# Rope's rotated half by a permutation matmul on the evacuated projection, in an 8-core hybrid attention block on Trainium2

## The chip, the cores and the metric

The kernel runs on one Trainium2 chip, on all 8 cores. Every core has one of the 8 batch rows (a sequence of 2048 tokens of width 1024) and the whole set of weights; the cores exchange nothing. The metric is the time of one execution on the device, in microseconds (us), and it is that of the slowest core. Engines are named as in the profile: PE is TensorE (matmuls), PEld its weight loads, DVE is VectorE, ACT is ScalarE, POOL is GpSimd, SP is SyncE, which here only issues DMAs.

## The reference

One decoder block with two branches: multi-head latent attention (8 heads) and chunked gated linear attention, merged by sigmoid gates. The change touches the rotary embedding of the first branch only:

```python
def apply_rope(x, cos, sin):
    half = MLA_ROPE // 2                      # 16
    x1 = x[..., :half].astype(jnp.float32)
    x2 = x[..., half:].astype(jnp.float32)
    return jnp.concatenate([x1 * cos - x2 * sin, x2 * cos + x1 * sin], axis=-1).astype(x.dtype)
...
        q = (rmsnorm(c_q, g_q[l]) @ w_uq[l]).reshape(B, S, MLA_HEADS, MLA_QK)
        q = jnp.concatenate([q[..., :MLA_NOPE], apply_rope(q[..., MLA_NOPE:], cos, sin)], axis=-1)
...
        k_rope = apply_rope(k_r[:, :, None, :], cos, sin)
```

Each head's query has 64 plain and 32 rotary entries; the key's 32 rotary entries are shared by all heads. Rope is x * cos + rot(x) * sin, where rot(x) swaps the two halves of 16 and changes the sign of one.

## The kernel before, in words

Activations are kept transposed: features on partitions, tokens along the free dimension, in four chunks c = 0 to 3 of 512 tokens. The program is one straight list for each engine, in the order in which the Python code emits it; an engine works its list strictly in order and waits on semaphores that `Prog.op` derives from the buffers an instruction reads and writes. So a waiting instruction holds up all that was emitted behind it on its engine. The 8 PSUM banks are named by number, and reading or writing a bank orders engines against each other.

The stages on each core, with their times in the profiled execution:

1. Constants, loads, first rmsnorm and transposes (to about 70 us). DVE and POOL build small constants (lines 300 to 310). They all belong to one buffer, `cst`, so that each waits for the one before it, across engines too. Behind them in POOL's list stand 16 memsets of the rope frequencies (line 391), then the casting DMAs of the weights. SP's list has three loads of x and of g_in, then pos (which waits for those memsets), g_q, g_kv, and then the rest of x.
2. Preparation (70 to 82.7 us): DVE scales the weight blocks and builds the rotated copies `wkrot` (line 509) and `wuqrot` (lines 562 and 563), then copies the transposed cos and sin tables out of PSUM (`rope_tail`).
3. `phase1a` (line 514, about 83 to 170 us): for each chunk 40 matmuls of the latent projections, 8 matmuls for the key's rotary part k_r into bank 4 and 8 with the rotated weights into bank 5, then rope on DVE; at the end of each chunk two or three pieces of the first head (below).
4. `attention` (line 644, about 170 to 417 us): for each of 8 heads 40 steps. A step n issues the score matmul S(n) into one of three banks and its exponential on ACT, and behind it the matmul PV(n - 2). When a chunk's last PV is out, ACT takes Ln and Exp of the row sums (the division), and DVE multiplies them into `oT`. After every third step (positions 2, 5, 8, ..., 29 of a head) one of ten pieces that prepare the next head is put between S(n) and PV(n - 2): q(0), k(0), q(1), k(1), v(0), q(2), k(2), q(3), k(3), v(1), called q0, k0 and so on here. The last head has no pieces.
5. The second branch, the projections and the output (from 417 us), which the change does not touch.

A piece q(c) (line 598) before: three matmuls into bank 0 or 7 (96 rows: 64 plain, 32 rotary), three with `wuqrot` into bank 1, an evacuation of the 64 plain rows to `qT` (ACT for the first head, DVE for the others), and on DVE the product with cos, the product with sin, and their sum. A piece k(c) (line 613): two matmuls into bank 0 for even c, 1 for odd c, an evacuation and a copy of the rotary rows, both on DVE. So k1 and k3 write the bank from which DVE reads the product with sin of q1 and q3, and k0 and k2 the one from which it reads the product with cos of q0 and q2. A piece v (line 623) has 16 small matmuls into bank 0 or 1 and one evacuation on DVE.

Of the kernel before, what the change touches and what calls it, by code (L numbers as in the profile page):

```python
# [6 lines left out]
F32 = mybir.dt.float32  # L7
BF16 = mybir.dt.bfloat16
I32 = mybir.dt.int32
AF = mybir.ActivationFunctionType  # L10
ALU = mybir.AluOpType
# [173 lines left out]
def MM(out, lhsT, rhs, start=True, stop=True):  # L185
    return lambda e: e.matmul(out, lhsT=lhsT, rhs=rhs, start=start, stop=stop)  # L186
# [6 lines left out]
def ACTV(out, in_, func, **kw):  # L193
    return lambda e: e.activation(out=out, in_=in_, func=func, **kw)  # L194


def TT(out, in0, in1, op):
    return lambda e: e.tensor_tensor(out=out, in0=in0, in1=in1, op=op)  # L198


def TS(out, in0, s1, op0, s2=None, op1=None):
    if op1 is None:
        return lambda e: e.tensor_scalar(out=out, in0=in0, scalar1=s1, scalar2=None, op0=op0)  # L203
    return lambda e: e.tensor_scalar(out=out, in0=in0, scalar1=s1, scalar2=s2, op0=op0, op1=op1)  # L204
# [6 lines left out]
def CP(out, in_):  # L211
    return lambda e: e.tensor_copy(out=out, in_=in_)  # L212


def MS(ap, v):
    return lambda e: e.memset(ap, v)  # L216


def r3(ap, a):
    return ap.rearrange("p (a b) -> p a b", a=a)  # L220


def build_program():
# [23 lines left out]
    P = Prog(nc)  # L247
    A = Arena(nc, 210000)
    psum = nc.alloc_psum_tensor("psum", [128, 4096], F32)
    psum_b = psum.bitcast(BF16)  # L250
    PB = [Buf(f"ps{i}", excl=True) for i in range(8)]
# [19 lines left out]
    def bank(i):  # L271
        return psum[:, i * 512:(i + 1) * 512]
# [10 lines left out]
    mask01 = A.tile(BF16, 128)  # L283
    iota_i = A.tile(I32, 128)
    eps_t = A.tile(F32, 1)
    mhalf = A.tile(F32, 2)
    lnq_t = A.tile(F32, 1)
    junk = A.tile(BF16, D)
    junk_b = Buf("junk")
    cst = Buf("consts")  # L290
# [14 lines left out]
    P.op("dve", TS(maskb, iota_i, 0, ALU.is_lt, -30000.0, ALU.mult), reads=[cst], writes=[cst])  # L305
    P.op("dve", TS(mask01, iota_i, 0, ALU.is_ge), reads=[cst], writes=[cst])
    P.op("pool", MS(ones_b, 1.0), writes=[cst])
    P.op("pool", MS(eps_t, EPS), writes=[cst])
    P.op("pool", MS(mhalf, -0.5), writes=[cst])
    P.op("pool", MS(lnq_t, math.log(128.0 ** -0.5)), writes=[cst])  # L310
# [26 lines left out]
    def proj_fns(lhs_of_kc, m_rows, c, pb):  # L337
        return [MM(bank(pb)[0:m_rows, :], lhs_of_kc(kc), hT[:, kc, c * 512:(c + 1) * 512], start=(kc == 0), stop=(kc == 7))
                for kc in range(8)]

    def hTc(c):
        return hT_b[4 * c:4 * c + 4]
# [5 lines left out]
    cqT = r3(A.tile(BF16, 3 * S), 3)  # L348
    ckvT = r3(A.tile(BF16, 2 * S), 2)
    cq_b = [Buf(f"cq{c}") for c in range(NC4)]  # L350
# [6 lines left out]
    sq_b = [Buf(f"sq{i}") for i in range(4)]  # L357
    rtmp = [A.tile(F32, 512) for _ in range(4)]
    rtmp_b = [Buf(f"rt{i}") for i in range(4)]
    wkrot = r3(A.tile(BF16, 8 * 32), 8)  # L360
    wkrot_b = Buf("wkrot")

    wuq = r3(A.tile(BF16, 3 * 768), 3)
    wuqrot = A.tile(BF16, 3 * 8 * 96).rearrange("p (k h e) -> p k h e", k=3, h=8)
    wukv = r3(A.tile(BF16, 2 * 1024), 2)
    wuq_b, wuqrot_b, wukv_b = Buf("wuq"), Buf("wuqrot"), Buf("wukv")
    gq_t = A.tile(F32, 3)
    gkv_t = A.tile(F32, 2)
    m_rope = A.mark()
# [131 lines left out]
    W1A = {}  # L501
# [4 lines left out]
        w2, w2b = stream(win_d, 512, 160)  # L506
        W1A.update(w0=w0, w0b=w0b, w1=w1, w1b=w1b, w2=w2, w2b=w2b)

    def wkrot_prep():
        w2, w2b = W1A["w2"], W1A["w2b"]  # L510
        P.op("dve", TS(wkrot[:, :, 0:16], w2[:, :, 144:160], -1.0, ALU.mult), reads=[w2b], writes=[wkrot_b])
        P.op("dve", CP(wkrot[:, :, 16:32], w2[:, :, 128:144]), reads=[w2b], writes=[wkrot_b])

    def phase1a(after_chunk):
        w0, w0b, w1, w1b, w2, w2b = (W1A[k] for k in ("w0", "w0b", "w1", "w1b", "w2", "w2b"))
        for c in range(NC4):
            latent_norm(cqT, cq_b, 3, 384.0, [(w0, w0b, 0), (w0, w0b, 128), (w1, w1b, 0)], c)
            latent_norm(ckvT, ckv_b, 2, 256.0, [(w1, w1b, 128), (w2, w2b, 0)], c)
            P.op("pe", proj_fns(lambda kc: w2[:, kc, 128:160], 32, c, 4), reads=[w2b] + hTc(c), writes=[PB[4]])
            P.op("pe", proj_fns(lambda kc: wkrot[:, kc, :], 32, c, 5), reads=[wkrot_b] + hTc(c), writes=[PB[5]])  # L520
            sl = slice(c * 512, (c + 1) * 512)
            P.op("dve", TT(ktmp[0][0:32, :], bank(4)[0:32, :], cos2T[:, sl], ALU.mult), reads=[PB[4], rope_b], writes=[ktmp_b])
            P.op("dve", TT(ktmp[1][0:32, :], bank(5)[0:32, :], sin2T[:, sl], ALU.mult), reads=[PB[5], rope_b], writes=[ktmp_b])
            P.op("dve", TT(krope[0:32, sl], ktmp[0][0:32, :], ktmp[1][0:32, :], ALU.add), reads=[ktmp_b], writes=[krope_b[c]])
            ln_tick(flush=True)
            after_chunk(c)
# [14 lines left out]
    for hf in range(2):  # L541
        load_block(k3(wukv_d)[:, :, hf * 512:(hf + 1) * 512], 2, 512, wukv[:, :, hf * 512:(hf + 1) * 512], wukv_b, sem=f"d_wukv{hf}")
        wsc.append(lambda hf=hf: P.op("dve", TT(wukv[:, :, hf * 512:(hf + 1) * 512], wukv[:, :, hf * 512:(hf + 1) * 512],
                                                gkv_t.unsqueeze(2).to_broadcast([128, 2, 512]), ALU.mult), reads=[gsm], writes=[wukv_b]))
    P.op("pool", MS(wuqrot.rearrange("p k h e -> p (k h e)"), 0.0), writes=[wuqrot_b])
    for i in range(NT + 2):
        if i < NT:
            p0_A(i)
# [6 lines left out]
                rope_items.pop(0)()  # L555
    while rope_items:
        rope_items.pop(0)()
    wkrot_prep()
    while wsc:
        wsc.pop(0)()  # L560
    wuq4 = wuq.rearrange("p k (h e) -> p k h e", h=8)
    P.op("dve", TS(wuqrot[:, :, :, 64:80], wuq4[:, :, :, 80:96], -1.0, ALU.mult), reads=[wuq_b], writes=[wuqrot_b])
    P.op("dve", CP(wuqrot[:, :, :, 80:96], wuq4[:, :, :, 64:80]), reads=[wuq_b], writes=[wuqrot_b])
    for f_ in rope_tail:
        f_()
    tap("hT", hT)
# [8 lines left out]
    qT = [A.tile(BF16, S) for _ in range(2)]  # L575
    kT = [A.tile(BF16, S) for _ in range(2)]
    vaug = [r3(A.tile(BF16, NT * 128), NT) for _ in range(2)]
    qT_b = [[Buf(f"q{i}_{c}") for c in range(NC4)] for i in range(2)]
# [15 lines left out]
    def phase2_pieces(h):  # L594
        i = h % 2
        pieces = []

        def q_piece(c):
            def f():
                sl = slice(c * 512, (c + 1) * 512)  # L600
                ba = (0, 7)[c % 2]
                P.op("pe", [MM(bank(ba)[0:96, :], wuq[:, kc, h * 96:(h + 1) * 96], cqT[:, kc, sl], start=(kc == 0), stop=(kc == 2)) for kc in range(3)],
                     reads=[wuq_b, cq_b[c]], writes=[PB[ba]])
                P.op("pe", [MM(bank(1)[0:96, :], wuqrot[:, kc, h, :], cqT[:, kc, sl], start=(kc == 0), stop=(kc == 2)) for kc in range(3)],
                     reads=[wuqrot_b, cq_b[c]], writes=[PB[1]])
                P.op("act" if h == 0 else "dve", (ACTV(qT[i][0:64, sl], bank(ba)[0:64, :], AF.Copy) if h == 0 else CP(qT[i][0:64, sl], bank(ba)[0:64, :])), reads=[PB[ba]], writes=[qT_b[i][c]])
                i0, i1 = (c % 2) * 2, (c % 2) * 2 + 1
                P.op("dve", TT(ropet[i0][64:96, :], bank(ba)[64:96, :], cos2T[:, sl], ALU.mult), reads=[PB[ba], rope_b], writes=[ropet_b[i0]])
                P.op("dve", TT(ropet[i1][64:96, :], bank(1)[64:96, :], sin2T[:, sl], ALU.mult), reads=[PB[1], rope_b], writes=[ropet_b[i1]])
                P.op("dve", TT(qT[i][64:96, sl], ropet[i0][64:96, :], ropet[i1][64:96, :], ALU.add), reads=[ropet_b[i0], ropet_b[i1]], writes=[qT_b[i][c]])  # L610
            return f

        def k_piece(c):
            def f():
                sl = slice(c * 512, (c + 1) * 512)
                pb = c % 2
                P.op("pe", [MM(bank(pb)[0:64, :], wukv[:, kc, h * 128:h * 128 + 64], ckvT[:, kc, sl], start=(kc == 0), stop=(kc == 1)) for kc in range(2)],
                     reads=[wukv_b, ckv_b[c]], writes=[PB[pb]])
                P.op("dve", CP(kT[i][0:64, sl], bank(pb)[0:64, :]), reads=[PB[pb]], writes=[kT_b[i][c]])
                P.op("dve", CP(kT[i][64:96, sl], krope[0:32, sl]), reads=[krope_b[c]], writes=[kT_b[i][c]])  # L620
            return f

        def v_piece(g):
            def f():
                pb = g % 2
                fns = []
                for tt in range(8):
                    t = g * 8 + tt
                    for kc in range(2):
                        fns.append(MM(bank(pb)[:, tt * 64:(tt + 1) * 64], ckvT[:, kc, t * 128:(t + 1) * 128],  # L630
                                      wukv[:, kc, h * 128 + 64:h * 128 + 128], start=(kc == 0), stop=(kc == 1)))
                P.op("pe", fns, reads=[wukv_b] + ckv_b[2 * g:2 * g + 2], writes=[PB[pb]])
                vo = 0 if h % 2 == 0 else 64
                P.op("dve", CP(vaug[i][:, g * 8:(g + 1) * 8, vo:vo + 64], r3(bank(pb), 8)), reads=[PB[pb]], writes=[va_b[i][g]])
            return f

        for c in range(NC4):
            pieces.append(q_piece(c))
            pieces.append(k_piece(c))
            if c % 2 == 1:  # L640
                pieces.append(v_piece(c // 2))
        return pieces
# [486 lines left out]
```

How the kernel before makes its waits and increments, by code:

```python
                def body(engine, items=items):  # L148
                    for waits, fns, inc in items:
                        for sn, v in waits:
                            engine.wait_ge(self.semh[sn], v)
                        for i, f in enumerate(fns):
                            ins = f(engine)
                            if i == len(fns) - 1 and inc is not None:
                                ins.then_inc(self.semh[inc[0]], inc[1])
```

## Time and profile before

| what | us |
|---|---|
| median of 2 runs (1043.55 and 1047.96) | 1045.75 |
| the profiled execution | 1048.73 |
| its span, first to last instruction, on the slowest core (core 4) | 1047.2 |
| spans of the other seven cores | 1026.7 to 1043.2 |
| PE busy on core 4, all stages | 832.6 |
| DVE busy | 468.8 |
| ACT busy | 479.6 |

The profile is of one execution, on core 4. A busy PE is a modelled number: the ends of matmuls overlap the starts of the next. In the views, a row gives start, duration, engine, line, operation, shape and count, and in brackets the idle time of the engine before it with what ended that time. A matmul's shape 128*96 128x512 is that of its weights (128 rows contracted, 96 columns) and of what streams through them; all matmuls of the stages above come from the helper line 186, so pieces are told apart by shape: 128*96 is q, 128*64 is k, 128*128 with 128x64 is v, 96*128 is S.

### The profile page before, as it was taken

The numbers are of one execution on the slowest core, as the hardware profiler recorded it, in microseconds if no ns is written. First come the engines' busy times: TensorE is split into PE (matmuls) and PEld (weight loads), VectorE is DVE, ScalarE is ACT, GpSimd is POOL, SyncE is SP. The second block draws the span as 40 slices with busy tenths as digits, with TensorE's granted clock in tenths as the row PEclk, the third lists the DMA queues.
The fourth block names the chain that finished last, engine by engine and source line by source line (L and its number), as shares of the span: only waits on it lengthen the run. The fifth ranks groups of instructions, "written<-read, shape, count | busy, mean of one in ns | idle before, by whom it ended". The sixth has DMA issues, their size and how long they took to land.

```text
span 1047.2 us, 14618 instructions; the slowest of 8 cores (1026.7 to 1047.2 us)
## 1 busy us (share of the span) xinstructions
PE 832.6 (80%) x4447; PEld 409.6 (39%) x4520; DVE 468.8 (45%) x807; ACT 479.6 (46%) x1035; POOL 82.5 (8%) x154
## 2 busy tenths in 40 slices
PE   1247887887878887399999987987578989898994
PEld 0123333343333332144555544554333444443441
DVE  2564336556556561022544662557612332222565
ACT  2673344767777779122545653456411212121433
POOL 2101000000000000300001230012400000100011
PEclk9998898999999999699889997899879999999998
DMA  9820000000000000942000005000192323610386
GB/s 140 214 84 1 1 1 0 1 1 2 1 1 1 1 2 1 107 58 31 10 1 1 1 4 78 1 2 1 15 207 31 41 31 41 81 21 1 106 250 207
DMA packets 49134, 46.51 MB, mean 44 GB/s; under 512 B 6545, under 2 KB 42641, under 8 KB 49058
## 3 DMA queue, kind: packets, MB, share of 16 engines
q0 software_dynamic: 41120, 27.69, 17.3%
q1 hardware_dynamic: 7938, 17.87, 6.4%
q8 instruction: 39, 0.64, 0.2%
q14 instruction: 37, 0.30, 0.1%
HBM read 56.47 MB, written 8.39 MB: 62 GB/s over the span
## 4 chain that ended last, share of the span: by engine, by line
PE 64%; DMA 10%; DVE 9%; issue 9%; ACT 6%; POOL 1%; DVEq 0%; ACTq 0%; POOLq 0%; SPq 0%
PE psum L186 62%; ACT arena L194 6%; DMA out<-arena 4%; DVE arena L198 4%; DMA arena<-w_in 3%; DVE arena L212 3%; DVE arena L208 2%; DMA arena<-x 2%; PE psum L190 2%; DMA arena<-g_q 1%; ACT L194 0%; DVE arena L203 0%; POOL arena L216 0%; DVEq L151 0%; ACTq L151 0%
## 5 line engine op out<-in xcount | busy, mean ns | idle before, releaser
L186 PE MATMUL psum<-arena 128*128 128x512 bf16 (+10 forms) x4099 | 803.0, 349 | 121.9 <-DVE arena L198 34.3
L186 PEld LDWEIGHTS psum<-arena 128*128 128x128 bf16 (+4 forms) x4172 | 382.3, 102 | 534.6 <-issue 235.4
L194 ACT ACTIVATE arena<-psum 128x512 bf16<-128x512 f32 (+5 forms) x690 | 341.3, 534 | 418.5 <-PE psum L186 404.6
L194 ACT ACTIVATE arena<-arena 128x1 f32<-128x1 f32 (+5 forms) x232 | 125.3, 557 | 100.6 <-DVE arena L208 67.1
L198 DVE TENSOR_TENSOR arena<-psum,arena 64x512 bf16<-64x512 f32 (+3 forms) x168 | 98.2, 585 | 119.4 <-PE psum L186 45.4
L198 DVE TENSOR_TENSOR arena<-arena 128x512 bf16<-128x512 bf16 (+4 forms) x175 | 99.8, 581 | 115.2 <-ACT arena L194 105.6
L208 DVE SCALAR_TENSOR_TENSOR arena<-arena,psum 128x512 bf16<-128x512 f32 (+1 forms) x120 | 68.4, 589 | 173.6 <-ACT arena L194 105.6
L190 PE MATMUL psum<-arena 128*128 128x128 bf16 (+1 forms) x348 | 43.2, 263 | 78.7 <-DVE arena L208 53.6
L212 DVE CAST arena<-psum 64x512 bf16<-64x512 f32 (+2 forms) x116 | 70.7, 610 | 74.6 <-PE psum L186 72.7
L208 DVE SCALAR_TENSOR_TENSOR arena<-arena 128x1024 bf16<-128x1024 f32 (+2 forms) x36 | 43.6, 1217 | 52.5 <-ACT arena L194 23.1
L190 PEld LDWEIGHTS psum<-arena 128*128 128x128 bf16 (+1 forms) x348 | 29.7, 115 | 88.5 <-issue 87.1
L216 POOL MEMSET arena<- 128x2 f32 (+7 forms) x27 | 9.2, 350 | 369.0 <-DVE arena L198 334.1
L126 POOL DMA_DIRECT2D arena<-w_in x26 | 23.2, 905 | 185.3 <-PE psum L186 89.5
L203 DVE TENSOR_SCALAR arena<-psum,arena 128x256 bf16<-128x256 f32 x64 | 30.8, 481 | 7.2 <-POOL arena L198 3.7
L194 ACT ACT_TABLE_LOAD x9 | 11.5, 1283 | 36.1 <-PE psum L186 30.4
L208 DVE SCALAR_TENSOR_TENSOR arena<-psum,arena 128x512 f32<-128x512 f32 x32 | 22.0, 688 | 6.9 <-PE psum L186 5.9
L204 POOL TENSOR_SCALAR arena<-arena 128x2 f32<-128x2 f32 x32 | 6.1, 192 | 223.2 <-ACT arena L194 223.2
L198 POOL TENSOR_TENSOR arena<-arena 128x2 f32<-128x2 f32 x32 | 22.1, 691 | 4.8 <-POOL arena L204 0.2
L212 DVE COPY arena<-psum 32x512 f32<-32x512 f32 (+2 forms) x20 | 12.4, 627 | 16.7 <-PE psum L186 15.1
L884 DVE TENSOR_TENSOR_SCAN arena<-arena 128x512 f32<-128x512 f32 x16 | 18.7, 1207 | 0.3 <-ACT arena L194 0.2
L126 POOL DMA_DIRECT2D out<-arena x16 | 8.6, 535 | 119.1 <-DVE arena L208 119.1
L194 ACT ACTIVATION_READ_ACCUMULATOR arena<-psum 128x1 f32 x64 | 12.4, 194 | 0.0
(16 smaller groups left out, 45.0 us busy)
## 6 DMA issues: line engine op xcount, KB each, us to landing
arena<-x SPq DMA_DIRECT2D x32, 512.0 KB, 5.9
arena<-w_in POOLq DMA_DIRECT2D x24, 512.0 KB, 10.6
out<-arena POOLq DMA_DIRECT2D x16, 512.0 KB, 6.4
arena<-w_proj_gla POOLq DMA_DIRECT2D x4, 512.0 KB, 10.5
arena<-w_out POOLq DMA_DIRECT2D x4, 512.0 KB, 6.2
arena<-w_proj_mla POOLq DMA_DIRECT2D x4, 256.0 KB, 5.5
arena<-w_uq POOLq DMA_DIRECT2D x2, 288.0 KB, 16.2
arena<-g_in SPq DMA_DIRECT2D x1, 512.0 KB, 10.3
```

Source lines behind the costliest of these rows:

```text
L126: self.q[queue].append((waits, [lambda e: e.dma_start(out=out, in_=in_, **kw)], (sem, 16)))
L186: return lambda e: e.matmul(out, lhsT=lhsT, rhs=rhs, start=start, stop=stop)
L190: return lambda e: e.transpose(out=out, in_=in_, identity=ident)
L194: return lambda e: e.activation(out=out, in_=in_, func=func, **kw)
L198: return lambda e: e.tensor_tensor(out=out, in0=in0, in1=in1, op=op)
L203: return lambda e: e.tensor_scalar(out=out, in0=in0, scalar1=s1, scalar2=None, op0=op0)
L204: return lambda e: e.tensor_scalar(out=out, in0=in0, scalar1=s1, scalar2=s2, op0=op0, op1=op1)
L208: return lambda e: e.scalar_tensor_tensor(out=out, in0=in0, scalar=scalar, in1=in1, op0=op0, op1=op1)
L212: return lambda e: e.tensor_copy(out=out, in_=in_)
L216: return lambda e: e.memset(ap, v)
L884: add(lambda i2=i2, l=l: P.op("dve", lambda e: e.tensor_tensor_scan(out=gA[i2][l], data0=rmask, data1=gB[i2][l], initial=0.0, op0=ALU.mult ...
```

## The change

The rotated copies of the weights go. rot(x) is now made from x itself: the projection is evacuated to SBUF as bf16, and one matmul with a constant signed permutation (`rotT` of 32 rows for the key, `rqT` with only its rotary block filled for the query) writes the rotated half. For the query the evacuation to `qT` now takes all 96 rows; for the key there is a new evacuation `krb` on ACT. Six small DVE instructions build the constants, and four DVE instructions and one POOL memset of the weight copies are gone.

```diff
     P.op("pool", MS(ones_b, 1.0), writes=[cst])
+    P.op("dve", TS(rtmpf[0], iota_i, 16, ALU.is_equal), reads=[cst], writes=[cst])
+    P.op("dve", TS(rtmpf[1], iota_i, -16, ALU.is_equal), reads=[cst], writes=[cst])
+    P.op("dve", TT(rotT, rtmpf[0], rtmpf[1], ALU.subtract), reads=[cst], writes=[cst])
+    P.op("dve", CP(rqT, rotT), reads=[cst], writes=[cst])
+    P.op("dve", MS(rqT[0:64, :], 0.0), reads=[cst], writes=[cst])
+    P.op("dve", MS(rqT[64:80, 0:64], 0.0), reads=[cst], writes=[cst])
     P.op("pool", MS(eps_t, EPS), writes=[cst])
...
             P.op("pe", proj_fns(lambda kc: w2[:, kc, 128:160], 32, c, 4), reads=[w2b] + hTc(c), writes=[PB[4]])
-            P.op("pe", proj_fns(lambda kc: wkrot[:, kc, :], 32, c, 5), reads=[wkrot_b] + hTc(c), writes=[PB[5]])
+            P.op("act", ACTV(krb[0:32, :], bank(4)[0:32, :], AF.Copy), reads=[PB[4]], writes=[krb_b])
+            P.op("pe", MM(bank(5)[0:32, :], rotT[0:32, 0:32], krb[0:32, :]), reads=[krb_b, cst], writes=[PB[5]])
...
-    P.op("pool", MS(wuqrot.rearrange("p k h e -> p (k h e)"), 0.0), writes=[wuqrot_b])
...
-    wkrot_prep()
...
-    P.op("dve", TS(wuqrot[:, :, :, 64:80], wuq4[:, :, :, 80:96], -1.0, ALU.mult), reads=[wuq_b], writes=[wuqrot_b])
-    P.op("dve", CP(wuqrot[:, :, :, 80:96], wuq4[:, :, :, 64:80]), reads=[wuq_b], writes=[wuqrot_b])
...
                      reads=[wuq_b, cq_b[c]], writes=[PB[ba]])
-                P.op("pe", [MM(bank(1)[0:96, :], wuqrot[:, kc, h, :], cqT[:, kc, sl], start=(kc == 0), stop=(kc == 2)) for kc in range(3)],
-                     reads=[wuqrot_b, cq_b[c]], writes=[PB[1]])
-                P.op("act" if h == 0 else "dve", (ACTV(qT[i][0:64, sl], bank(ba)[0:64, :], AF.Copy) if h == 0 else CP(qT[i][0:64, sl], bank(ba)[0:64, :])), reads=[PB[ba]], writes=[qT_b[i][c]])
+                P.op("act" if h == 0 else "dve", (ACTV(qT[i][0:96, sl], bank(ba)[0:96, :], AF.Copy) if h == 0 else CP(qT[i][0:96, sl], bank(ba)[0:96, :])), reads=[PB[ba]], writes=[qT_b[i][c]])
+                P.op("pe", MM(bank(1)[0:96, :], rqT[0:96, 0:96], qT[i][0:96, sl]), reads=[qT_b[i][c], cst], writes=[PB[1]])
```

PE's list in `attention`, from q0 (96x512) to k0 (64x512) of the second head's preparation, before:

```order
L186 MATMUL psum<-arena 96x512 x3
L186 MATMUL psum<-arena 96x512 [waits E_dve]
L186 MATMUL psum<-arena 96x512 x2
L186 MATMUL psum<-arena 128x512 [waits E_act]
L186 MATMUL psum<-arena 128x128 x2
L186 MATMUL psum<-arena 128x384 [waits E_act]
L186 MATMUL psum<-arena 128x512
L186 MATMUL psum<-arena 128x256 [waits E_act]
L186 MATMUL psum<-arena 128x512
L186 MATMUL psum<-arena 64x512 [waits E_dve]
```

The fourth 96x512 waits for DVE's earlier reads of bank 1. The same place in the changed kernel:

```order
L186 MATMUL psum<-arena 96x512 x3
L186 MATMUL psum<-arena 96x512 [waits E_dve]
L186 MATMUL psum<-arena 128x512 [waits E_act]
L186 MATMUL psum<-arena 128x128 x2
L186 MATMUL psum<-arena 128x384 [waits E_act]
L186 MATMUL psum<-arena 128x512
L186 MATMUL psum<-arena 128x256 [waits E_act]
L186 MATMUL psum<-arena 128x512
L186 MATMUL psum<-arena 64x512 [waits E_dve]
```

Two matmuls are gone, and the fourth now waits for the evacuation of this same piece, with the S and PV of three steps behind it.

PE's list in `phase1a`, end of the first chunk, as a difference (32x512 is the key's rotary part, 96x512 q0, 64x512 k0):

```order
-L186 MATMUL psum<-arena 32x512 x16
-L186 MATMUL psum<-arena 128x512 [waits E_act] x2
-L186 MATMUL psum<-arena 96x512 [waits E_dve]
-L186 MATMUL psum<-arena 96x512 x5
-L186 MATMUL psum<-arena 64x512 [waits E_dve,E_act]
+L186 MATMUL psum<-arena 32x512 x8
+L186 MATMUL psum<-arena 32x512 [waits E_act]
+L186 MATMUL psum<-arena 128x512 x2
+L186 MATMUL psum<-arena 96x512 [waits E_dve]
+L186 MATMUL psum<-arena 96x512 x2
+L186 MATMUL psum<-arena 96x512 [waits E_act]
+L186 MATMUL psum<-arena 64x512 [waits E_dve]
```

Seven of the key's 16 matmuls are gone, and the ninth waits for ACT's evacuation; the two 128x512 behind it sum the squares of the key-value latent.

DVE's list at the start of the program, as a difference (the last two rows are the first rmsnorm and the positions):

```order
 L204 TENSOR_SCALAR arena<-arena 128x128 [waits E_dve]
 L203 TENSOR_SCALAR arena<-arena 128x128 [waits E_dve]
+L203 TENSOR_SCALAR arena<-arena 128x128 [waits E_pool]
+L203 TENSOR_SCALAR arena<-arena 128x128 [waits E_dve]
+L198 TENSOR_TENSOR arena<-arena 128x128 [waits E_dve]
+L212 COPY arena<-arena 128x128 [waits E_dve]
+L216 MEMSET arena 64x128 [waits E_dve]
+L216 MEMSET arena 16x64 [waits E_dve]
 L208 SCALAR_TENSOR_TENSOR arena<-arena 128x1024 [waits d_xs0,E_act,d_m2]
 L212 CAST arena<-arena 128x16 [waits d_m1]
```

POOL's memset of `eps_t` and all that stands behind it in POOL's list now come after the six new instructions, since they share `cst`.

## Rows read from the trace of the kernel before

**Rows 1.** The page: the span, and PE's busy time, share and instructions

```profile
span 1047.2 us, 14618 instructions; the slowest of 8 cores (1026.7 to 1047.2 us)
...
PE 832.6 (80%) x4447; PEld 409.6 (39%) x4520; DVE 468.8 (45%) x807; ACT 479.6 (46%) x1035; POOL 82.5 (8%) x154
```

**Rows 2.** Windows: stretch, its us, busy us of each engine, PEclk, DMA share, GB/s

```profile
82.70:170.00 87.30, 68.94 (x290) 28.27 (x295) 34.45 (x54) 35.56 (x61) 3.50 (x2) 0.89 0.00 1
170.00:393.00 223.00, 185.13 (x1113) 84.63 (x1132) 131.62 (x211) 160.85 (x333) 0.00 (x0) 0.98 0.00 1
```

**Rows 3.** Waits, 171.9 to 393 us: total us, times, longest

```profile
PE psum L186 <- DVE arena L198: 19.4, 20, 1.5
```

**Rows 4.** Timeline in attention, piece q2: start, us, engine, what

```profile
282.13 0.82 PE L186 MATMUL psum<-arena 128*96 128x512 bf16 x3 [0.45 <-DVE arena L212]
...
283.06 0.68 DVE L212 CAST arena<-psum 64x512 bf16<-64x512 f32 x1 [1.07 <-PE psum L186]
...
284.19 0.60 ACT L194 ACTIVATE arena<-psum 128x512 bf16<-128x512 f32 x1 [1.75 <-PE psum L186]
```

**Rows 5.** Timeline of the same head, q0 (from 267.15) to k0

```profile
268.59 0.63 ACT L194 ACTIVATE arena<-arena 64x512 f32<-64x512 f32 x1
...
269.32 0.68 DVE L198 TENSOR_TENSOR arena<-psum,arena 64x512 bf16<-64x512 f32 x1 [7.11 <-PE psum L186]
...
269.93 0.67 DVE L212 CAST arena<-psum 64x512 bf16<-64x512 f32 x1
270.63 1.41 DVE L198 TENSOR_TENSOR arena<-psum,arena 32x512 f32<-32x512 f32 x2
271.47 0.97 PE L186 MATMUL psum<-arena 128*64 128x512 bf16 x4 [1.21 <-DVE arena L198]
```

**Rows 6.** Timeline of the same head, q1 (from 273.21) to k1

```profile
274.69 0.68 DVE L212 CAST arena<-psum 64x512 bf16<-64x512 f32 x1
...
276.96 1.69 PE L186 MATMUL psum<-arena 128*64 128x512 bf16 x8 [1.14 <-DVE arena L198]
...
278.19 0.60 ACT L194 ACTIVATE arena<-psum 128x512 bf16<-128x512 f32 x1 [1.94 <-PE psum L186]
```

**Rows 7.** Timeline of the same head, q3 (from 286.62) to the step behind v1

```profile
287.53 0.68 DVE L212 CAST arena<-psum 64x512 bf16<-64x512 f32 x1 [0.46 <-PE psum L186]
...
289.80 2.30 PE L186 MATMUL psum<-arena 128*64 128x512 bf16 x8 [0.74 <-DVE arena L198]
...
293.75 0.60 ACT L194 ACTIVATE arena<-psum 128x512 bf16<-128x512 f32 x1 [0.90 <-PE psum L186]
```

**Rows 8.** Windows around k0 of an earlier head: columns as in rows 2

```profile
204.60:208.00 3.40, 1.74 (x9) 0.47 (x8) 2.82 (x5) 1.95 (x5) 0.00 (x0) 1.00 0.00 0
208.10:211.40 3.30, 3.10 (x9) 1.38 (x8) 2.16 (x5) 2.63 (x5) 0.00 (x0) 0.50 0.00 0
```

**Rows 9.** Timeline: k0 of two earlier heads

```profile
207.16 0.59 PE L186 MATMUL psum<-arena 128*64 128x512 bf16 x2 [1.21 <-DVE arena L198]
...
239.83 0.59 PE L186 MATMUL psum<-arena 128*64 128x512 bf16 x2 [1.48 <-DVE arena L198]
```

**Rows 10.** The chain that ended last, at the start of the program: start, us, what

```profile
2.44 0.24 DVE arena L203
...
2.80 0.22 POOL arena L216
...
7.50 12.48 DMA arena<-g_q
...
20.45 11.94 DMA arena<-x
```

**Rows 11.** Timeline of DVE, the end of the preparation

```profile
76.10 0.26 DVE L212 COPY arena<-arena 128x384 bf16<-128x384 bf16 x1
```

**Rows 12.** Timeline in phase1a, end of the second chunk

```profile
116.50 2.28 DVE L198 TENSOR_TENSOR arena<-arena 128x512 bf16<-128x512 bf16 x3 [11.18 <-ACT arena L194]
...
123.92 1.03 PE L186 MATMUL psum<-arena 128*64 128x512 bf16 x2 [3.41 <-DVE arena L198]
```

More of the change, by code:

```diff
@@ L285, in build_program @@
     eps_t = A.tile(F32, 1)
+    rotT = A.tile(BF16, 128)
+    rqT = A.tile(BF16, 128)
+    rtmpf = [A.tile(F32, 128) for _ in range(2)]
     mhalf = A.tile(F32, 2)
@@ L359, in build_program @@
     rtmp_b = [Buf(f"rt{i}") for i in range(4)]
-    wkrot = r3(A.tile(BF16, 8 * 32), 8)
-    wkrot_b = Buf("wkrot")
+    krb = A.tile(BF16, 512)
+    krb_b = Buf("krb")
     wuq = r3(A.tile(BF16, 3 * 768), 3)
-    wuqrot = A.tile(BF16, 3 * 8 * 96).rearrange("p (k h e) -> p k h e", k=3, h=8)
     wukv = r3(A.tile(BF16, 2 * 1024), 2)
-    wuq_b, wuqrot_b, wukv_b = Buf("wuq"), Buf("wuqrot"), Buf("wukv")
+    wuq_b, wukv_b = Buf("wuq"), Buf("wukv")
     gq_t = A.tile(F32, 3)
@@ L507, in phase1a_weights @@
         W1A.update(w0=w0, w0b=w0b, w1=w1, w1b=w1b, w2=w2, w2b=w2b)
[L509 to L512, printed above, removed]
     def phase1a(after_chunk):
@@ L557, in build_program @@
         rope_items.pop(0)()
-    wkrot_prep()
     while wsc:
         wsc.pop(0)()
-    wuq4 = wuq.rearrange("p k (h e) -> p k h e", h=8)
-    P.op("dve", TS(wuqrot[:, :, :, 64:80], wuq4[:, :, :, 80:96], -1.0, ALU.mult), reads=[wuq_b], writes=[wuqrot_b])
-    P.op("dve", CP(wuqrot[:, :, :, 80:96], wuq4[:, :, :, 64:80]), reads=[wuq_b], writes=[wuqrot_b])
     for f_ in rope_tail:
```

## The prediction

> **What bounds the kernel now.** I read the page first, then windows by stage, then the waits and the timeline of one head in the stage that the change touches most. On the page the reader is to see that PE is busy 832.6 of 1047.2 us [rows 1] and no other engine above 46% of the span, so that matmuls taken away look like time won. The windows say where the two changed stages stand: `phase1a` takes 87.3 us, attention with pieces 223.0 us [rows 2]. In the latter PE is busy 185 and ACT 161 us, neither fully: the stage is bound by PE and ACT handing work to each other (S to the exponential, the exponential to PV), and every hand-over that is late is time. PE waits there for DVE's rope 20 times, 19.4 us in all [rows 3]; those are the pieces k0, k1 and k3, which need a bank that DVE still reads.
>
> **What is removed.** Three matmuls of 512 columns take 0.82 us and two take 0.59 [rows 4, 9], so one more costs 0.22 in a row. 32 pieces q lose two matmuls each and four chunks lose seven each: 92 x 0.22 = 20 us less work for PE. That would be the gain if PE never waited for the evacuation.
>
> **What is added, in attention (7 heads, 28 pieces q on DVE's evacuation).** The fourth matmul now needs this piece's own evacuation, and behind it in PE's list stand the PV and S of three steps, which feed ACT. The three q matmuls are issued, their results evacuated by DVE (0.68 us), then the rotation runs. The hand-over back to PE takes 0.14 us: the first of the two products that start at 270.63 ends at about 271.33, and k0, which waits for it, starts at 271.47 [rows 5]. The widening from 64 to 96 rows I cost at nothing: the free size is the same, and DVE takes 0.68 us for a product on 64 rows and 1.41 for two on 32 [rows 5], so rows do not count.
>
> Piece by piece, in the head of rows 4 to 7:
> - q2: the six matmuls from 282.13 let PE go on at 282.13 + 6 x 0.22 = 283.45. Now the evacuation ends at 283.74, the rotation starts at 283.88 and PE goes on at 284.10: 0.65 late. ACT had been idle for 1.75 us just then [rows 4], so nothing hides it: +0.65.
> - q3: the same arithmetic (evacuation to 288.21, PE goes on at 288.57 instead of 287.92): 0.65. k3 waited 0.74 us for the product with sin [rows 7], which does not come later, so PE's own list has that back. But ACT starts its next exponentials 0.65 later, the division behind them too, and DVE's multiplication by it stands ahead of k3's evacuation, for which v1 waits; the step behind v1 starts on an idle ACT [rows 7]. I count +0.65.
> - q0: DVE first has to multiply the previous head's last chunk, which waits for ACT's Exp (to 269.22); then come the evacuation (to 270.60) and the rotation (270.74) [rows 5]. PE goes on at 270.96 instead of 268.47, 2.5 late. Before, k0 stood waiting 1.21 us until 271.47 anyway. The three steps in between are narrow ones, about 1 us of matmuls, so k0 now starts near 272.0: +0.55 for PE and about as much for ACT.
> - q1: DVE again has a multiplication ahead, so the evacuation runs from 274.69 [rows 6], now from about 275.15, and PE goes on 1.7 late. k1 waited 1.14 for the product with sin, ACT 1.94 [rows 6]; with the 0.55 from q0 already in, both come out where they were: +0.
>
> Sum for a head 0.55 + 0 + 0.65 + 0.65 = 1.85, for seven 13.0 us. Bounds: with every wait hidden, two matmuls less in each of 28 pieces, 28 x -0.44 = -12; with nothing absorbed, (2.5 + 1.7 + 0.65 + 0.65) x 7 = 38.
>
> The Trainium skill (Perfetto Trace Analysis, Matmuls) has a rule that speaks against this change: matmul groups should be independent and rotate through banks, so that the evacuation of one overlaps the next. The trace agrees that it did overlap: the cast at 283.06 runs inside the six matmuls [rows 4]. By the rule alone all 28 pieces pay 0.65, 18 us instead of 13; the rows of q1 say that a wait that was there already takes it up.
>
> **The clock.** PE's granted clock falls to its lower level (0.50, 1.2 GHz) now and then in attention: in the window from 208.10 it is 0.50, just behind a window in which PE was busy 1.74 of 3.40 us because of q0 and k0 [rows 8]. That head took 239.83 - 207.16 = 32.67 us from k0 to k0, the next one 271.47 - 239.83 = 31.64 [rows 5, 9]: one such stretch costs 1.0 us there, where k1's wait takes up a part. At most it costs half of PE's busy time in it, 1.55 us [rows 8]. The changed kernel has PE idle behind q0 from 267.97 to 270.74, 2.8 us in one piece, at six heads, and 0.9 us at q2, behind the 0.45 us that stood there. Over the stage the clock was 0.98 [rows 2], few stretches. I estimate six more on a core, most behind q0: 6 x 1.2 = 7 us. Bounds: 0 (the clock stays), and two at each head, 14 x 1.55 = 22.
>
> **The start.** Six DVE instructions come before POOL's `eps_t`, at the pitch of 0.33 to 0.36 us at which the constants follow each other (2.44 to 2.80 [rows 10]): 2.0 us. Behind `eps_t` stand 16 memsets, then pos, g_q, g_kv and the fourth load of x in SP's list, and the weight loads in POOL's. The chain ran through exactly these: 12.48 us waiting for g_q and 11.94 for x [rows 10]. But those 12 us are mostly waiting among the weight loads, which start later too while the first loads of x go faster. From 0 to 2.0; I take 1.2.
>
> **Preparation and phase1a.** Four DVE instructions of 0.2 to 0.3 us go [rows 11], just ahead of the table copies, which mostly wait for PE's transposes: -0.5 to 0, I take -0.1. In `phase1a` PE loses 7 x 0.22 = 1.5 us of key matmuls per chunk and gains a wait for ACT's copy (0.6 us behind Ln and Exp). It does not matter: the chunk ends when DVE gets through ten products, from 116.50, which waits for ACT, to k0 at 123.92, for which PE had already waited 3.41 us [rows 12]. Neither end moves. 0; bounds -8 (all PE time saved there, 4 x 1.98) and +3 (one more stretch at 1.2 GHz in two chunks; the clock there is 0.89 on the mean [rows 2]). The POOL memset that goes has nothing waiting for it: 0.
>
> **Sum.** 13.0 + 7 + 1.2 - 0.1 + 0 = 21.1 us on the profiled execution of 1048.73, that is 1069.8. That execution was 3.0 us above the median of the runs, 1045.75, so I predict 1067 (2.0% more). A change of 2% (20.9 us) is about what can be told from none here, and the forecast lies on that line.
>
> **Rivals.**
> - The waits as above, and the clock holds. For it: the low stretches before were few [rows 2], and steps of 1.2 us idle mostly did not bring one (the head from 239.83 had a wait of 1.48 and none [rows 9]). Against it: 2.8 us in one piece is twice that. 1067 - 7 = 1060. The Trainium skill (TensorE: Matmul & The Clock Gate, A second HAM failure mode: psum-queue depth-cycling) says that short idle times between matmul groups make the clock swing and cost throughput; by that rule the 7 us come, and the trace agrees in one head [rows 8].
> - The clock falls at nearly every q0 and q2, and a slow PE makes ACT late as well: 14 x 1.2 = 17 instead of 7: 1077.
> - Not slower: the new wait takes the place of waits that PE has already. PE's list has back 0.74 at k3 and 1.21 at k0 [rows 5, 7], and if ACT has enough exponentials in hand to bridge 0.65 us at q3 as at q1, only q2 is left, 7 x 0.65 = 4.6, with the clock unchanged and the start hidden in the loads: 1050. It turns into a gain when q2 is bridged too (1045) and `phase1a` gives back PE time (to 1040). It decides at ACT: its idle time in front of the first exponential behind q2 and q3 would have to stay at 1.75 and 0.9 [rows 4, 7]; I expect 0.65 more at each.
>
> **How the numbers follow.** The forecast (waits and some low stretches, 1060 to 1074): 0.55. Clock holds: 0.18. Clock falls everywhere: 0.15. Not slower: 0.12. The limit of 2% is at 1066.7, the middle of the forecast: of its 0.55 I put 0.33 above, since the slowest of eight cores is timed, and 0.14 of the third case: slower 0.47. Within 2%: 0.22 of the forecast, 0.18, 0.01 of the third case and 0.10 of the last: 0.51. Faster by over 2% would need 1025, beyond all the PE time that goes: 0.02. The range leaves out most of the last rival at the bottom (0.10) and the top of the third (0.06): 1051 to 1081; the forecast's own range is 1060 to 1074.
>
> **What the changed profile would show.** Right: 96x512 matmuls preceded by an idle time of about 0.9 us released by DVE's cast in each head at q2 and q3, of 2.8 and 1.6 us at q0 and q1; k1's and k3's waits for DVE's products mostly gone; k0 to k0 of 33.5 us instead of 31.6, more where PEclk is 0.5; PE busy some 20 us less; `phase1a` of unchanged length. Wrong: a head of 32 us (waits absorbed), of over 36 us (PE starves ACT more than worked out), a shorter `phase1a`, or a start that moves by 4 us.

## The result and the profile after

| | before | after |
|---|---|---|
| median of 10 and of 11 runs, us | 1044.18 | 1079.32 |
| the profiled execution | 1048.73 | 1083.2 |

The changed kernel is slower: the ratio is 1.0325 (95% interval 1.0301 to 1.0349), and the medians are 35.1 us apart. The ratio is of means and leaves out one execution of each kernel that took over 8% longer (1139.72 and 1171.71 us). The forecast was 1067, with a range of 1051 to 1081. The time lies inside the range, 2 us below its top, but above the forecast's own 1060 to 1074 and 2 us from the second rival, in which the clock falls at nearly every q0 and q2 (1077). So the direction held, and one large term, the clock's, did not.

To see where the time came in, I cut the trace of every core at three instructions: the first projection matmul (128x512), the first score matmul S, and the last S. These are medians over the eight cores, worked out from the traces, in us; "low" is how long the granted clock was 0.50 (1.2 GHz).

| stage | before | after | difference |
|---|---|---|---|
| start and preparation | 77.0 | 79.2 | +2.2 |
| `phase1a` | 87.5 (low 15.2) | 88.8 (low 32.6) | +1.3 |
| attention | 247.4 (low 10.4) | 279.0 (low 53.3) | +31.6 |
| the rest | 623.0 | 622.7 | -0.3 |

The four differences make 34.8 us; the medians of all runs differ by 35.1 and the two profiled executions by 34.5. Nine tenths of it is attention, where the low time is five times what it was.

The page of the changed kernel answers to [rows 1]:

```profile
span 1081.7 us, 14527 instructions; the slowest of 8 cores (1060.4 to 1081.7 us)
...
PE 854.9 (79%) x4428; PEld 406.3 (38%) x4428; DVE 470.2 (43%) x809; ACT 484.9 (45%) x1039; POOL 80.3 (7%) x153
```

PE has fewer matmuls and is busy 22 us longer: a busy time is also a clock. This core, core 0, shows a third level besides (at the end), so the rows that follow are of core 2. They answer to [rows 2], with the same columns; the second stretch is 7 us longer than there:

```profile
82.70:170.00 87.30, 63.36 (x264) 24.82 (x267) 34.08 (x53) 37.48 (x65) 3.20 (x2) 0.82 0.00 1
170.00:400.00 230.00, 174.53 (x927) 73.79 (x943) 118.69 (x189) 146.64 (x299) 0.00 (x0) 0.89 0.00 1
```

The mean clock of the attention stage went from 0.98 to 0.89, and ACT does less in a longer stretch (146.6 of 230 us against 160.9 of 223): it is fed later. The waits of core 2, 171.9 to 393 us (total us, times, longest), answer to [rows 3]:

```profile
PE psum L186 <- DVE arena L212: 38.9, 37, 2.8
...
PE psum L186 <- DVE arena L198: 0.2, 1, 0.2
```

The wait of k0, k1 and k3 for DVE's products, 19.4 us before, is gone, and a wait for DVE's cast (line 212) of 38.9 us has taken its place. The groups by form of the same stretch (count, busy us and mean ns, idle before) say whose wait it is: 35.3 us stand before the rotation, 1.4 us each.

```profile
L186 PE MATMUL psum<-arena 96*96 96x512 bf16 x25 | 11.1, 442 | 35.3 <-DVE arena L212 35.3
```

A q2 of core 2, line by line, answers to [rows 4]:

```profile
297.69 0.82 PE L186 MATMUL psum<-arena 128*96 128x512 bf16 x3 [0.45 <-DVE arena L212]
...
298.62 0.69 DVE L212 CAST arena<-psum 96x512 bf16<-96x512 f32 x1 [1.07 <-PE psum L186]
...
299.45 0.54 PE L186 MATMUL psum<-arena 96*96 96x512 bf16 x1 [0.94 <-DVE arena L212]
...
301.00 0.60 ACT L194 ACTIVATE arena<-psum 128x512 bf16<-128x512 f32 x1 [3.00 <-PE psum L186]
```

The cast on 96 rows takes 0.69 us, as on 64, and the rotation starts 0.14 behind it: both as in the forecast. But ACT's idle time is 3.00 us here, against 1.75 in [rows 4]; 0.65 of the difference was forecast. The windows of the same core (columns as above), around the rotation of a q0 at 210.37, behind that of a q0 at 283.30, and around this q2, show the rest; they answer to [rows 8]:

```profile
207.00:210.70 3.70, 0.91 (x5) 0.42 (x4) 1.73 (x3) 2.10 (x5) 0.00 (x0) 1.00 0.00 0
210.80:214.20 3.40, 3.40 (x12) 1.23 (x11) 2.01 (x4) 1.71 (x4) 0.00 (x0) 0.50 0.00 0
...
282.50:289.30 6.80, 5.78 (x17) 2.27 (x19) 4.24 (x8) 3.36 (x7) 0.00 (x0) 0.50 0.00 0
296.00:299.50 3.50, 1.46 (x6) 0.49 (x6) 2.24 (x4) 1.99 (x5) 0.00 (x0) 1.00 0.00 0
299.60:303.00 3.40, 3.18 (x9) 1.18 (x9) 1.80 (x3) 1.39 (x3) 0.00 (x0) 0.50 0.00 0
```

Around 210 and 299 us PE stood idle for the cast at full clock, and within half a microsecond of the rotation's start the clock went to 0.50. The rotation's neighbours, S and PV, then start 0.43 us apart instead of 0.22, and ACT waits for them. All ten low stretches that begin in attention on core 2 begin within a microsecond of a q0's or a q2's rotation, five of each kind. Five of the ten last 3.4 us and five 6.8, like the one from 282.50; those of the kernel before all lasted 3.4.

### The profile page after: what moved, and what is told of

Read it like the earlier page. It is cut to its first block, busy times and chain, and to the rows that moved or that the text cites. A ratio compares the mean times of both kernels' runs of the same rounds, so it can differ in the third digit from the quotient of the medians.

```text
span 1081.7 us, 14527 instructions; the slowest of 8 cores (1060.4 to 1081.7 us)
## 1 busy us (share of the span) xinstructions
PE 854.9 (79%) x4428; PEld 406.3 (38%) x4428; DVE 470.2 (43%) x809; ACT 484.9 (45%) x1039; POOL 80.3 (7%) x153
## 4 chain that ended last, share of the span: by engine, by line
PE 65%; DMA 9%; DVE 9%; ACT 8%; issue 7%; POOL 1%; DVEq 0%; ACTq 0%; POOLq 0%; SPq 0%
PE psum L186 63%; ACT arena L194 7%; DMA out<-arena 4%; DVE arena L212 4%; DMA arena<-w_in 3%; DVE arena L208 2%; DVE arena L198 2%; PE psum L190 2%; DMA arena<-x 2%; DMA arena<-g_q 1%; DVE arena L203 0%; ACT L194 0%; POOL arena L216 0%; DVEq L151 0%; ACTq L151 0%
## 5 line engine op out<-in xcount | busy, mean ns | idle before, releaser
L186 PE MATMUL psum<-arena 128*128 128x512 bf16 (+8 forms) x4080 | 825.6, 359 | 137.3 <-DVE arena L212 50.5
L194 ACT ACTIVATE arena<-psum 128x256 bf16<-128x256 f32 (+4 forms) x694 | 347.1, 534 | 450.4 <-PE psum L186 438.7
L198 DVE TENSOR_TENSOR arena<-arena 128x512 bf16<-128x512 bf16 (+6 forms) x176 | 100.1, 579 | 120.8 <-ACT arena L194 111.8
L212 DVE CAST arena<-psum 64x512 bf16<-64x512 f32 (+3 forms) x116 | 70.9, 611 | 95.3 <-PE psum L186 93.6
L216 POOL MEMSET arena<- 128x2 f32 (+6 forms) x26 | 7.1, 284 | 410.0 <-DVE arena L198 371.4
```

## The experiments

The theory: the new wait costs attention about 13 us, and the idle time that it makes lowers the clock, which costs the rest. Rivals: the wait alone costs all of it; the clock is lower because PE has less work, not because it waits; the key's path or the start has a share.

**1. The wait filled.** Matmuls that nothing needs run while PE waits for the cast: 12 at q0, 4 at the others. The rotation waits as before.

```diff
+                if h > 0:
+                    P.op("pe", [MM(bank(1)[0:96, :], rqT[0:96, 0:96], cqT[0:96, 0, sl]) for _ in range(12 if c == 0 else 4)], reads=[cq_b[c], cst], writes=[PB[1]])
                 P.op("pe", MM(bank(1)[0:96, :], rqT[0:96, 0:96], qT[i][0:96, sl]), ...
```

> The changed kernel, with idle matmuls put between the three q matmuls and the rotation for heads 1 to 7: 12 at q0, 4 at q1, q2 and q3, into bank 1, which the rotation then overwrites. PE waits for the evacuation as before this edit, but works meanwhile. Theory A (the wait costs about 13 us by itself and the rest of the loss in attention, about 18 us, is the clock that the idle PE loses): the granted clock of the attention stage comes back from 0.86 to 0.95 or more, and the time from 1079 to 1058 to 1066. Rival B (the wait itself costs everything, the clock is only a symptom without price, since ACT sets the pace): 1074 to 1085. Rival C (28 pieces x 4 to 12 more matmuls get in the way): above 1085.

Measured: 1062.64 us, ratio to before 1.0151 (1.0129 to 1.0172). Attention takes 260.5 us, low 3.8. Its window (core 7) and its group of 96x512 matmuls (171.9 to 393 us), now with the idle ones in it; behind them ACT's row behind a q2 that starts at 286.38:

```profile
170.00:400.00 230.00, 204.81 (x1201) 94.67 (x1200) 130.58 (x209) 156.21 (x322) 0.00 (x0) 1.00 0.00 1
...
L186 PE MATMUL psum<-arena 96*96 96x512 bf16 x189 | 49.9, 380 | 4.9 <-DVE arena L212 4.0
...
289.11 1.57 ACT L194 ACTIVATE arena<-psum 128x512 bf16<-128x512 f32 x3 [2.43 <-PE psum L186]
```

The clock is 1.00, and the filling delays almost nothing: in 27 of the 28 pieces q of core 7 its last matmul starts 0.3 to 0.7 us before the cast ends, and the rotation starts 0.15 us behind the cast, as it does in the changed kernel. Only in the first piece, still at the low clock, does the filling end after the cast, and the rotation starts 2.0 us behind it. ACT's idle time behind q2 is 2.43 us, 0.68 more than in [rows 4], where 0.65 was forecast; the rest of the 3.00 above is the clock's. More work on PE made the stage 18.5 us faster (279.0 to 260.5). That puts the price of the clock at 18.5 us for 53.3 - 3.8 = 49.5 us of low time, 0.37 us for each, or 1.27 for a stretch of 3.4 us.

The heads of the changed kernel, without any filling, give nearly the same price. On its six cores without the third level a head (from one q0's first matmul to the next one's) without low time takes 33.6 to 33.7 us, and one with about 10.2 us of low time 37.75 (median of 21 heads): 0.40 us for each. A head of the filled kernel without low time also takes 33.6 to 33.7 us.

**2. No wait.** The rotation of heads 1 to 7 reads the latent, which has long been there, with the same instructions in the same order, so PE no longer waits for the cast.

```diff
-                P.op("pe", MM(bank(1)[0:96, :], rqT[0:96, 0:96], qT[i][0:96, sl]), reads=[qT_b[i][c], cst], writes=[PB[1]])
+                src_ = qT[i][0:96, sl] if h == 0 else cqT[0:96, 0, sl]
+                P.op("pe", MM(bank(1)[0:96, :], rqT[0:96, 0:96], src_), reads=[qT_b[i][c] if h == 0 else cq_b[c], cst], writes=[PB[1]])
```

> The changed kernel, but for heads 1 to 7 the rotation matmul reads rows of the q latent that are ready long before, instead of this piece's evacuated rows: the same instructions on every engine, without the new wait. The rotated half of the query is then made of other data. Theory A (the wait is the cause, and of the low clock too): attention is as long as before the change or up to 8 us shorter, since 56 matmuls are gone; time 1038 to 1048. Rival D (the clock falls because PE has less to do, not because it waits): the clock in attention stays below 0.93 and the time above 1060.

Measured: 1043.89 us, ratio 0.9962 (0.9947 to 0.9978); attention 239.9 us, low 4.4. The groups of the pieces k and of the rotation (core 6, 171.9 to 393 us), and behind them the stage's window on core 0:

```profile
L186 PE MATMUL psum<-arena 128*64 128x512 bf16 x56 | 16.7, 380 | 23.6 <-DVE arena L198 23.0
L186 PE MATMUL psum<-arena 96*96 96x512 bf16 x27 | 10.5, 390 | 0.0
...
170.00:400.00 230.00, 182.66 (x1098) 79.82 (x1118) 132.96 (x212) 174.25 (x363) 0.00 (x0) 1.00 0.00 1
```

With as few matmuls as the changed kernel, the clock stays up once the wait is gone, so less work is not what lowers it. (Five cores have 4.2 to 4.4 us of low time, three 10.1 to 16.9; before, the cores had 6.6 to 17.2.) Between this run and the first the clock is alike on the median, so with the waits attention takes 260.5 - 239.9 = 20.6 us longer than without them. Against before the stage is 7.5 us shorter, some 2 of them the clock's by the price of 0.37 (6 us less low time); the saved matmuls do not reach their bound of 12, because the pieces k still wait 23.0 us for DVE's products (19.4 before).

**3. The key's path alone.** The query is as before (with `wuqrot`); the key has the permutation.

```diff
+                P.op("pe", [MM(bank(1)[0:96, :], wuqrot[:, kc, h, :], cqT[:, kc, sl], start=(kc == 0), stop=(kc == 2)) for kc in range(3)],
+                     reads=[wuqrot_b, cq_b[c]], writes=[PB[1]])
...
-                P.op("pe", MM(bank(1)[0:96, :], rqT[0:96, 0:96], qT[i][0:96, sl]), reads=[qT_b[i][c], cst], writes=[PB[1]])
```

> Only the key's part of the change: rotation of the key by the small matmul in the projection stage, queries with the rotated weight copy as before. Theory A (the stage is set by ACT and DVE there, PE's saved 1.5 us a chunk and its new wait for ACT both lie beside it): 1044 to 1048, ratio 0.998 to 1.005, 1 us of it at the start. Rival E (the stage pays too, by a lower clock at the chunks' starts): 1050 to 1058. Rival F (saved matmuls count): 1036 to 1041.

Measured: 1046.35 us, ratio 0.9999 (0.998 to 1.0017). Attention 246.5 us (before 247.4); `phase1a` 88.2 (before 87.5), with low time 27.4 against 15.2. The key's part of the change is worth nothing that can be measured: 28 matmuls less, and a stage that is 0.7 us longer at a lower clock.

**4. The rotation two steps later.** The rotation, the product with sin and the sum are issued behind the S of the step after the next, so that PE has work during the cast.

```diff
+                def rot():
+                    P.op("pe", MM(bank(1)[0:96, :], rqT[0:96, 0:96], qT[i][0:96, sl]), reads=[qT_b[i][c], cst], writes=[PB[1]])
...
+                if h == 0:
+                    rot()
+                else:
+                    late.append([2, rot])
...
+                while late and late[0][0] <= 0:
+                    late.pop(0)[1]()
```

> The changed kernel, with the rotation matmul and the two DVE instructions behind it issued two steps later (behind the score matmul of the second step) for heads 1 to 7, so that PE has work while DVE evacuates. Theory A: waits of 0.1 us or less in front of the rotation at q1, q2 and q3 and about 1.5 at q0, clock at 0.97 again, k1 and k3 wait as in the kernel before; time 1036 to 1048. Rival G (the wait moves on to k1 and k3, since the product with sin comes later, and keeps half of the loss): 1055 to 1068.

Measured: 1043.38 us, ratio 0.9971 (0.9953 to 0.9989); attention 241.7 us, low 11.0. One head's q0 and q1 (core 0):

```profile
266.27 3.27 PE L186 MATMUL psum<-arena 96*96 96x512 bf16 x14 [2.08 <-DVE arena L212]
...
271.05 0.72 PE L186 MATMUL psum<-arena 96*96 96x512 bf16 x4 [0.19 <-DVE arena L212]
...
272.49 0.59 PE L186 MATMUL psum<-arena 128*64 128x512 bf16 x2 [0.72 <-DVE arena L198]
```

At q1 (and q2, q3) 0.2 us of the wait is left. At q0 it is still 2.08, more than the 1.5 expected: the steps next to it are narrow, and two of them don't last as long as DVE's work. (The seventh experiment, with three steps there, bears this out.) k1's wait is 0.72 us, not longer than the 1.14 of [rows 6], so rival G's loss did not come.

**5 and 6. The filled kernel with one piece set free.** As the first experiment, but q1's (or q2's) rotation reads the latent without a wait or a filling.

```diff
+                free_ = h > 0 and c in (1,)
+                if h > 0 and not free_:
...
+                src_ = cqT[0:96, 0, sl] if free_ else qT[i][0:96, sl]
```

> As the kernel with the idle matmuls (attention there 260.5 us, first to last score matmul, median of the cores), but at q1 of heads 1 to 7 the rotation reads ready rows of the q latent, without idle matmuls: no wait at q1 (the rotated half of that chunk's query is made of other data). The prediction's piece-by-piece working says that q1's wait costs nothing, since k1 waits for the product with sin anyway: attention 258 to 261. Rival (each of the four pieces pays its share of the 13 us, and the two matmuls saved count 0.43 more): 7 x (0.47 x 4 / 4 + 0.43) = 6 us less or more, 254 or below.

> The same with q2 freed instead of q1. The working says q2's wait is open to its full 0.65 us a head and the two matmuls saved count as well, 0.43: 7 x 1.08 = 7.6 us less than 260.5, that is 252 to 254.5. Rival of equal shares: 254 to 257; if q2 too were absorbed: 259 or more.

Measured, one execution each (1066.41 and 1053.04 us): attention 260.0 us with q1 free and 253.6 with q2 free, against 260.5 with all waits; the clock is alike (low 3.8 and 3.7). The times of single executions differ outside attention too, so the stage is what is compared. Freeing q1 gives back next to nothing (0.5 us), freeing q2 gives 6.9 us, the two saved matmuls included. For q2 alone equal shares would have been 254 or more, only 0.4 us away; it is q1's 260.0, against 254 or below, that speaks against them. So two waits of like kind have different prices, as the forecast had worked out from the waits that stood there before.

**7. Both repairs.** The rotation three steps late at q0 and two elsewhere, and the six constants built behind the weight loads in a buffer of their own.

```diff
-    P.op("dve", TS(rtmpf[0], iota_i, 16, ALU.is_equal), reads=[cst], writes=[cst])
...
+    P.op("dve", TS(rtmpf[0], iota_i, 16, ALU.is_equal), reads=[cst, crot], writes=[crot])
...
+                    late.append([3 if c == 0 else 2, rot])
```

> The changed kernel with the rotation matmul issued later (three steps at q0, two at q1 to q3) and the six DVE instructions that build the constants put behind the weight loads, in a buffer of their own, so that no POOL memset waits for them. Theory: attention 239 to 242 us as with two steps, and the projection stage starts 1 to 2.2 us earlier than in the changed kernel (79.2, before 77.0; median of the cores). Time 1038 to 1043, ratio 0.993 to 0.998, the fastest of all. Rival (the start is bound by the DMAs, not by the constants): the stage starts at 79 to 80 again, time 1042 to 1045.

Measured: 1043.04 us, ratio 0.996 (0.994 to 0.9979); attention 240.0 us, low 4.3, level with the run without any wait (239.9). This beats both kernels: 0.4% under before and, by the two ratios to before (0.996 and 1.0325), 3.5% under the changed kernel. Against the fourth experiment it can't be told apart by the intervals. The time is at the upper edge of the 1038 to 1043 expected. The groups of the pieces k and of the rotation (core 1, 171.9 to 393 us):

```profile
L186 PE MATMUL psum<-arena 128*64 128x512 bf16 x56 | 16.8, 381 | 12.5 <-DVE arena L198 12.5
L186 PE MATMUL psum<-arena 96*96 96x512 bf16 x28 | 10.8, 387 | 6.6 <-DVE arena L212 6.1
```

The start did not shorten as expected, and the rival has the right number (79 to 80). The issue of pos on SP moved back, from 9.00 us in the changed kernel to 7.10 (7.07 before), but the first stage took 79.2 us, as in the changed kernel. That the DMAs bind it, the rival's reason, is not shown.

## Why the prediction was right, and where it was not

- **The waits in attention (13.0 us): right.** The filled kernel, which has the waits and hardly any low clock, is 13.1 us above before in that stage. Before had 6.6 us more low time, 2.4 us by 0.37 each, so the waits are 13.1 to 15.5. Heads without low time give 13.5: from q0 to q0 they take 31.6 to 31.8 us before and 33.6 to 33.7 in the filled and the changed kernel, 1.9 more in each of seven. One pair of the changed kernel is shown below: the rotations of two q0 on core 2, at 321.03 and 354.60, have hardly any low time between them and are 33.57 us apart, where 33.5 was forecast; the other pairs of that core are 35.0 to 38.0 apart. The idle times on core 2 were 0.94 at q2 and q3 (0.9 forecast) and 2.79 at six heads' q0 (2.8), but 0.94 to 1.26 at q1 (1.6).

```profile
321.03 3.94 PE L186 MATMUL psum<-arena 96*96 96x512 bf16 x19 [2.78 <-DVE arena L212]
...
354.60 5.15 PE L186 MATMUL psum<-arena 96*96 96x512 bf16 x14 [2.79 <-DVE arena L212]
```

- **The split by pieces: right for q1 and q2.** q1 at 0 is what experiment 5 shows (0.5 us in seven heads). For q2, taking the wait away should give back its 0.65 and the two saved matmuls, 7 x 1.09 = 7.6; it gave 6.9. q0 and q3 were not set free alone. The Trainium skill (Perfetto Trace Analysis, Matmuls) says that independent matmul groups should rotate through PSUM banks, so that the evacuation of one overlaps the next group's matmuls. The runs agree at q2, where giving the overlap up cost 6.9 us; at q1, where PE had a wait anyway, it cost next to nothing.
- **The clock (7 us): the step that failed, by the length of its stretches.** The forecast had six more low stretches on a core, at 1.2 us each, a price read from one stretch of 3.4 us [rows 8]. Seven more begin in attention (medians: 2 before, 9 after), so their number was nearly right, and so was the price of a short one, 1.27 us. But they are longer: of the 56 on the six cores without the third level, 26 last 6.8 us. Low time in attention rose by 42.9 us, as much as 12.6 stretches of 3.4 us, and at 0.37 that is 16 us; what the waits leave of the 31.6 us is 16 to 18. The prediction put most of the stretches behind q0. They begin as often at q2 (28) as at q0 (26), but 22 of the 26 at q0 last 6.8 us and only 4 of the 28 at q2 (the other two of the 56 begin in the last head). Before, none began at a q2, where the matmuls ran on through the cast.
- **The second rival (17 us for the clock, given 0.15): nearest in time, in part by luck.** It had a stretch of 1.2 us at every one of 14 places. The clock fell at about nine of the 13 with a new wait of that kind (q0 of six heads, q2 of seven), and the longer stretches made up for the missing ones.
- **The wait as the cause of the low clock: shown from both sides** by experiments 1 and 2: with PE kept busy in the same wait, or with the wait gone and the same work, the low time is 4 us on the median. The Trainium skill (TensorE: Matmul & The Clock Gate, A second HAM failure mode: psum-queue depth-cycling) says that short idle times between matmul groups make the clock swing and cost throughput; the runs agree, with 53.3 us of low time in attention against 10.4 before.
- **`phase1a` (0): nearly right.** +1.3 us, inside the bounds of -8 and +3, and of the kind that the upper bound named: low time went from 15.2 to 32.6 us. The key's path alone has 0.7 of it. Here 17.4 us more low time go with 1.3 us, 0.07 for each, so the 0.37 of attention holds for that stage and not for every one.
- **The start (1.2 us): open.** +2.2 on the medians, but the cores of the one execution of before lie between 75.7 and 82.7 us. All eight profiled executions with the change or a part of it have medians of 79.2 to 80.4, so some delay is likely; yet moving the constants away gave nothing back. The delay of pos is there (1.9 us; 2.0 was worked out); that it reaches the end of the stage is not shown.
- **PE busy 20 us less: wrong on the page, for the clock's sake.** It rose by 22 us. In experiment 2, where the clock stays up, it is 15.0 below before (817.6 against 832.6).
- **No gain of over 2% (chance 0.02): right.** The best arrangement found of the same edit gains 0.4%.

With the sizes that the runs gave, the sum is 15.5 + 16 + 1.3 + 2.2 = 35.0, against 35.1 measured. This is bookkeeping and no second test: its first two terms share out the 31.6 us of attention by the price of 0.37, and by the heads without low time they would be 13.5 and 18.

Open: which q0 and q2 lower the clock and which don't, why the stretches at q0 are mostly the longer ones, and what the rest of `phase1a`'s low time comes from.

## What to carry to other kernels

A matmul that needs the evacuation of the matmul just before it can cost twice on an engine that works in order: the wait, where no other wait stood there already, and TensorE's clock in what runs behind it, which here cost about as much again. Count such idle times over all pieces and heads, and don't price each low stretch at the only one that the old trace shows: here as many came as forecast, but about half of them were twice as long. The dependent matmul can be issued two or three steps later, behind work that is ready, which here took the whole loss away. Fewer matmuls were worth only what the next wait didn't take: of the 12 us that seven heads could have saved, some 5 came out with no new wait at all, and the clock gave about 2 more.

## What the runs showed of the hardware

- PE doing work that nobody needs made the kernel faster: 168 idle matmuls in attention brought 18.5 us.
- In the profiled execution of the changed kernel, cores 0 and 1 showed a granted clock of 0.81, between the two levels, in pieces from 85 to about 245 us, and the other six cores did not. On core 0 `phase1a` took 93.7 us, where six cores took 88 to 89; its attention stage, 278.4, does not stand out. Over 90 to 240 us the mean granted clock was 0.73 on core 0 and 0.85 on core 2. No other profiled execution of this study had that level, and the tables are medians of eight cores, so no stage figure here rests on it.
